# Both heads' probability tiles side by side in one tile, multiplied by the values and by the ones matrix in 256-column matmuls

## The edit

A probability tile now is 128 x 256 and holds both heads of one key tile. The loop over scores runs key tile by key tile, with both heads inside it. One chain of 256-column matmuls with the values and one with the ones matrix take the place of two each. The reciprocals and products of both heads stand behind the two chains. Both bias tables of a block are requested at its start. The 16 buffers of 128 columns become 8 of 256.

```diff
-        ptp = Rot(K.pool("ptp", [128, 128], BF16, 16))
+        ptp = Rot(K.pool("ptp", [128, 256], BF16, 8))
...
-                    for hh in range(2):
...
-                        for ti, tile in enumerate(alltiles):
+                    for ti, tile in enumerate(alltiles):
+                        pT2, pT2_b = ptp.next()
+                        pts[ti] = (pT2, pT2_b)
+                        for hh in range(2):
+                            R = slice(hh * 64, hh * 64 + 64)
+                            pTh = pT2[:, hh * 128:(hh + 1) * 128]
                             ps_, ps_b = K.ps()
                             P.op('pe', 'matmul', ps_[:, 0:N], lhsT=kT[R, tile * 128:(tile + 1) * 128], rhs=qT[R, q0:q0 + N],
                                  start=True, stop=True, r=[kT_b, qT_b], w=[ps_b])
...
+                    po, po_b = K.psacc()
+                    pd, pd_b = K.psacc()
+                    for ti, tile in enumerate(alltiles):
+                        pT2, pT2_b = pts[ti]
+                        P.op('pe', 'matmul', po[:, 0:256], lhsT=vT[:, tile, :], rhs=pT2[:, 0:256], start=(ti == 0), stop=(ti == nt_ - 1),
+                             r=[vT_b, pT2_b], w=[po_b], inc=(ti == nt_ - 1))
+                    for ti, tile in enumerate(alltiles):
+                        pT2, pT2_b = pts[ti]
+                        P.op('pe', 'matmul', pd[:, 0:256], lhsT=onesb[:], rhs=pT2[:, 0:256], start=(ti == 0), stop=(ti == nt_ - 1),
+                             r=[onesb_b, pT2_b], w=[pd_b], inc=(ti == nt_ - 1))
                     for hh in range(2):
                         R = slice(hh * 64, hh * 64 + 64)
-                        po, po_b = K.psacc()
-                        pd, pd_b = K.psacc()
...
-                        P.op('dve', 'reciprocal', out=rd[R, 0:N], in_=pd[R, 0:N], r=[pd_b], w=[rd_b])
+                        P.op('dve', 'reciprocal', out=rd[R, 0:N], in_=pd[R, Cc], r=[pd_b], w=[rd_b])
```

More of the change, by code:

```diff
@@ L706, in na_layer @@
                     alltiles = list(tiles) + ([24, 25] if cls is not None else [])
+                    assert N == 128
                     pts = {}
-                    bts = {}
-                    for hh in range(2):
-                        R = slice(hh * 64, hh * 64 + 64)
-                        hd = 2 * c + hh
-                        if cls is not None:
+                    bt3s = {}
+                    if cls is not None:
+                        for hh in range(2):
                             bt, bt_b = big.next()
                             bt3 = bt[:].rearrange("p c t -> p (c t)")[:, 0:nloc * 128].rearrange("p (t q) -> p t q", q=128)
-                            P.dma('sp', 'dma_start', out=bt3, in_=btab[cls, hd, 0:nloc].rearrange("t k q -> k t q"), w=[bt_b])
-                        for ti, tile in enumerate(alltiles):
+                            P.dma('sp', 'dma_start', out=bt3, in_=btab[cls, 2 * c + hh, 0:nloc].rearrange("t k q -> k t q"), w=[bt_b])
+                            bt3s[hh] = (bt3, bt_b)
+                    nt_ = len(alltiles)
+                    for ti, tile in enumerate(alltiles):
+                        pT2, pT2_b = ptp.next()
+                        pts[ti] = (pT2, pT2_b)
+                        for hh in range(2):
+                            R = slice(hh * 64, hh * 64 + 64)
+                            pTh = pT2[:, hh * 128:(hh + 1) * 128]
                             ps_, ps_b = K.ps()
@@ L719, in na_layer @@
                                  start=True, stop=True, r=[kT_b, qT_b], w=[ps_b])
-                            pT, pT_b = ptp.next()
-                            pts[(hh, ti)] = (pT, pT_b)
                             if cls is not None and ti < nloc:
+                                bt3, bt_b = bt3s[hh]
                                 ssb, ssb_b = t512.next()
@@ L725, in na_layer @@
                                      in1=bt3[:, ti, :], op0=ALU.mult, op1=ALU.add, r=[ps_b, bt_b], w=[ssb_b])
-                                P.op('act', 'activation', out=pT[:, 0:N], in_=ssb[:, 0:N], func=AF.Exp, r=[ssb_b], w=[pT_b])
+                                P.op('act', 'activation', out=pTh, in_=ssb[:, 0:N], func=AF.Exp, r=[ssb_b], w=[pT2_b])
                             else:
-                                P.op('act', 'activation', out=pT[:, 0:N], in_=ps_[:, 0:N], func=AF.Exp, scale=0.125,
-                                     r=[ps_b], w=[pT_b])
+                                P.op('act', 'activation', out=pTh, in_=ps_[:, 0:N], func=AF.Exp, scale=0.125,
+                                     r=[ps_b], w=[pT2_b])
@@ L730, in na_layer @@
                     for hh in range(2):
                         R = slice(hh * 64, hh * 64 + 64)
-                        po, po_b = K.psacc()
-                        pd, pd_b = K.psacc()
[L734 to L743, removed]
+                        Cc = slice(hh * 128, (hh + 1) * 128)
                         rd, rd_b = t512.next()
-                        P.op('dve', 'reciprocal', out=rd[R, 0:N], in_=pd[R, 0:N], r=[pd_b], w=[rd_b])
+                        P.op('dve', 'reciprocal', out=rd[R, 0:N], in_=pd[R, Cc], r=[pd_b], w=[rd_b])
@@ L746, in na_layer @@
                         oo, oo_b = t512.next()
-                        P.op('dve', 'tensor_tensor', out=oo[R, 0:N], in0=po[R, 0:N], in1=rd[R, 0:N], op=ALU.mult,
+                        P.op('dve', 'tensor_tensor', out=oo[R, 0:N], in0=po[R, Cc], in1=rd[R, 0:N], op=ALU.mult,
                              r=[po_b, rd_b], w=[oo_b])
```

## The computation

```python
s_loc = jnp.einsum('bnqhd,bnkhd->bhnqk', qr, kr).astype(F32) * scale
s_loc = s_loc + rpb_flat[:, bidx_r].astype(F32)[None]
s_loc = jnp.where(mask[None, None], s_loc, NEG_INF)
s_ctx = jnp.einsum('bnqhd,bchd->bhnqc', qr, k_ctx).astype(F32) * scale
p = jax.nn.softmax(jnp.concatenate([s_loc, s_ctx], axis=-1), axis=-1).astype(v.dtype)
return (jnp.einsum('bhnqk,bnkhd->bnqhd', p[..., :n_loc], vr)
        + jnp.einsum('bhnqc,bchd->bnqhd', p[..., n_loc:], v_ctx))
```

## The kernel as it stood

| | |
|---|---|
| time, median of 2 runs | 9258.7 us (9228.55 to 9288.85) |
| the profiled execution's own time; its span | 9225.56 us; 9224.0 us |
| attention stage of the slowest core, from the trace | 2197 to 3646 us, 1449 us |
| in it: PE, DVE, ACT busy | 786.3, 876.6, 436.6 us |
| one chunk of it (2920 to 3104.3 us): matmuls, granted clock | 744, 0.57 |
| a context block: from one first reciprocal to the next (2937.33, 2940.94, 2944.62 us) | 3.61 and 3.68 us |

### One profiled run, no edit

How to read it: one execution, slowest core, us unless ns; L and a number is a source line. 1 busy time by engine, 2 the same in 40 slices (tenths; PEclk the granted TensorE clock), 3 DMA queues, 4 the chain that set the end, 5 groups by cost and what they waited for, 6 DMA issues and landing times.

```text
span 9224.0 us, 122368 instructions; the slowest of 8 cores (9190.6 to 9224.0 us)
## 1 busy us (share of the span) xinstructions
PE 5256.6 (57%) x32790; PEld 3472.2 (38%) x32960; DVE 3449.2 (37%) x6779; ACT 2447.8 (27%) x5895; POOL 1526.3 (17%) x1408
## 2 busy tenths in 40 slices
PE   2777744776555555778556444455333467776444
PEld 2346633433433444434444222222111353465334
DVE  1331133223556665221111455566555113311333
ACT  0440122332322332232222222222222334401221
POOL 1100011000000001200000345455444221000110
PEclk5888877887555556889778666666565788888776
DMA  9431110444222222335222222222121214311101
GB/s 169 62 61 42 51 41 32 83 105 103 77 77 77 81 77 76 67 76 110 55 51 64 70 72 79 74 62 67 67 74 67 94 52 61 63 43 49 42 30 55
DMA packets 925470, 636.46 MB, mean 69 GB/s; under 512 B 321536, under 2 KB 884864, under 8 KB 912512
## 3 DMA queue, kind: packets, MB, share of 16 engines
q1 hardware_dynamic: 545856, 397.04, 14.4%
q0 software_dynamic: 181184, 107.76, 8.8%
q10 hardware_dynamic: 197760, 123.81, 4.3%
HBM read 512.25 MB, written 217.58 MB: 79 GB/s over the span
## 4 chain that ended last, share of the span: by engine, by line
PE 44%; DVE 19%; ACT 12%; issue 11%; DMA 10%; POOL 3%; DVEq 1%; ACTq 1%; SPq 0%; POOLq 0%
PE ps L183 44%; DVE t L183 7%; DVE arena L183 6%; ACT arena L183 5%; DVE big L183 4%; DMA bigb<-XBC_d 3%; ACT big L183 3%; POOL arena L183 2%; DVE stat L183 2%; DMA arena<-ada_w 1%; ACT t L183 1%; DMA ZT_d<-bigb 1%; POOL big L183 1%; ACT L183 1%; DVEq L180 1%
## 5 line engine op out<-in xcount | busy, mean ns | idle before, releaser
L183 PE MATMUL ps<-arena 128*128 128x512 bf16 (+3 forms) x11542 | 2088.5, 327 | 1215.1 <-DVE arena L183 416.9
L183 PEld LDWEIGHTS ps<-arena 128*128 128x128 bf16 (+1 forms) x11712 | 1055.9, 103 | 2511.3 <-issue 1727.6
L183 PE MATMUL ps<-bigb,arena 128*128 128x256 bf16 x8928 | 1096.0, 287 | 752.5 <-DVE bigb L183 437.1
L183 PEld LDWEIGHTS ps<-bigb,arena 128*128 128x128 bf16 x8928 | 903.1, 102 | 937.9 <-issue 786.3
L183 PE MATMUL ps<-big,cst_sb 128*128 128x256 f32 x1728 | 553.8, 491 | 598.5 <-ACT big L183 582.3
L183 PEld LDWEIGHTS ps<-big,cst_sb 128*128 128x128 f32 x1728 | 431.5, 256 | 712.9 <-issue 628.6
L183 PE MATMUL ps<-arena,cst_sb 128*128 128x512 f32 x768 | 586.0, 869 | 144.8 <-POOL arena L183 131.8
L183 POOL TENSOR_TENSOR X<-X,t 128x256 f32<-128x256 f32 x384 | 278.8, 726 | 2150.9 <-DVE t L183 2122.6
L183 POOL TENSOR_TENSOR arena<-t,cst_sb 128x512 f32<-128x512 f32 x384 | 460.1, 1212 | 544.3 <-PE ps L183 331.3
L183 ACT ACTIVATE t<-ps,PV 128x256 f32<-128x256 f32 x576 | 260.7, 471 | 1045.9 <-PE ps L183 1045.9
L183 DVE TENSOR_TENSOR arena<-arena 128x512 bf16<-128x512 f32 x384 | 447.4, 1184 | 150.7 <-ACT arena L183 142.9
(11 more groups left out here) (86 smaller groups left out, 5871.4 us busy)
## 6 DMA issues: line engine op xcount, KB each, us to landing
big<-btab SPq DMA_DIRECT2D x192, 320.0 KB, 3.6
arena<-ada_w POOLq DMA_DIRECT2D x24, 1024.0 KB, 11.7
arena<-conv_w_in POOLq DMA_DIRECT2D x96, 256.0 KB, 6.3
C_d<-t ACTq DMA_DIRECT2D x192, 128.0 KB, 1.8
big<-C_d SPq DMA_DIRECT2D x24, 1024.0 KB, 6.3
bigb<-XT_d SPq DMA_DIRECT2D x48, 512.0 KB, 3.6
YF_d<-big SPq DMA_DIRECT2D x24, 1024.0 KB, 5.1
big<-YF_d SPq DMA_DIRECT2D x24, 1024.0 KB, 4.8
```

Source lines behind the costliest of these rows:

```text
L183: ins = getattr(eng, fn[0])(*fn[1], **fn[2])
```

## Expected

TensorE and VectorE taking turns were taken to bound latent blocks (8.71 us): reciprocal 1.49 us later (1.43 mean), 0.4 back in scores, net 1.0 us x 128, about 130 us slower, 9390 us, range 9330 to 9460.

## Timing with the edit

The edit cost 2.8% of the run time.

The kernel became slower: 9535.67 us median of 11 runs against 9280.38 us of 10, a ratio of 1.0285 with an interval of 1.0236 to 1.0334, or about 264 us (0.0285 x 9280.38). The forecast was 1.4% slower, 9390 us, in a range to 9460.

The account below looks back on a forecast made before the run.

Parts of the forecast that it names:

- no columns saved, so no time on TensorE: Latent-block value and ones matmuls: half the instructions, same columns, 0.213 us per 256-column matmul, still 2.98 us for both heads.
- the common completion: Latent blocks: no denominator completes before the last, so VectorE's first reciprocal comes 1.49 us later with 7 tiles.
- the scores: Latent-block scores: VectorE's two idle gaps of about 0.39 us close with tiles outermost, giving 0.4 us back.
- tail and context blocks: VectorE's 3.82 us tail in latent blocks stays; context blocks, paced by six VectorE operations (about 3.7 us), don't change.
- The sum: Latent blocks: later reciprocal less the gain in scores, net 1.0 us for each of 128, about 130 us.
- The rival, TensorE's clock: Follow-up's rival, latent blocks: the extra 0.79 us is TensorE's, from the lower granted clock; ratio stays 1.028; no chance given.

## Review

### Why the prediction was wrong

**The main cause.** The stage of attention grew from 1441.5 to 1688.4 us (medians of 8 cores), 247 us of the 264 us that the ratio of 1.0285 stands for. Two causes share it: VectorE's first reciprocal now waits for the matmuls of both heads, and ScalarE waits for itself, since the kernel's own dependency tracking takes the two halves of a tile for one buffer. Each was switched by itself, with the changed order of the scores in all four kernels:

| stage, us | halves tracked apart | tile tracked as one |
|---|---|---|
| a pair of 128-column chains for each head | 1422.6 | 1582.5 |
| one pair of 256-column chains for both heads | 1584.6 | 1688.4 |

The wide (256-column) chains alone cost 162 us, the tracking of the tile as one buffer alone 160 us. Together they cost 266 us and not 322, since part of the waiting for exponentials runs beside the longer value chain: in a 7-tile block the tracking added 1.26 us between the first value matmul and the first ones matmul with narrow (128-column) chains (0.88 to 2.14) and 0.77 us with wide ones (1.47 to 2.24).

**Right: no columns saved, so no time on TensorE.** The forecast read that seven 128-column matmuls 0.74 us apart are bound by columns at 1.2 GHz. In the changed kernel seven 256-column ones with a last of 0.42 us take 1.70 us, (1.70 - 0.42) / 6 = 0.213 us apart, against 0.106 for 128 columns. The Trainium skill (TensorE: Matmul & The Clock Gate, Back-to-back issue gap) gives N / 1.2 ns for the gap of isolated matmuls of N columns at the lower clock, 107 and 213 ns. The traces agree, at a granted clock of 0.50 in both blocks. The Trainium skill (Perfetto Trace Analysis, Matmuls) also says that larger matmuls are more efficient than smaller ones when possible. Here they weren't: at either width the spacing was that of the columns alone, so there was no weight load left to hide.

**Right: the common completion.** The forecast was 1.49 us more until a 7-tile block's first reciprocal, since head 1's matmuls no longer hide under head 0's work on VectorE. With the halves tracked apart it was 1.47 us, in the mean of all 7-tile blocks (1.93 to 3.40 us from the first matmul of the chains to the reciprocal), and the change cost 143 us in the stage; the forecast for the whole change was 130. Issuing the denominators first, with all matmuls still wide, brought the stage to 1428.8 us, 156 less. So it isn't the wide matmul that costs but what waits for its end.

**Right in direction: the scores.** The forecast took 0.4 us back from VectorE's gaps in every latent block. In the changed kernel the scores of 7-tile blocks took 2.70 us for 3.03 in the mean, 0.33 less, but those of 6-tile blocks, a quarter of all, 2.27 for 2.32. With a pair of 128-column chains for each head again and the halves tracked apart, the stage gained only 18.9 us: a 7-tile block got 0.19 us shorter, since the value chain gave back 0.16 us (0.88 us to the first ones matmul for 0.72), and a 6-tile block 0.18 us longer.

**Right: tail and context blocks.** The part from the first reciprocal to the next block's scores took 3.85 us before and after in the mean of the 7-tile blocks, and context blocks still followed each other by 3.68 us.

**The step that failed: what the changed loop does to ScalarE.** The sum had no term for it. The forecast let the value chain start 0.4 us earlier and run through. But the two heads' exponentials now write halves of one tile that the kernel tracks as one buffer, and this kernel makes an engine wait for its own earlier write to a buffer. Before, two exponentials in a row never shared one. Their spacing went from about 0.21 us ((1.16 - 0.305) / 4, five in 1.16 us) to 0.31 us ((3.11 - 0.30) / 9, ten in 3.11 us); the first line is of the kernel before, the second of the changed one:

```profile
2988.12 1.16 ACT L183 ACTIVATE ptp<-t 128x128 bf16<-128x128 f32 x5 [5.24 <-DVE t L183]
...
2981.04 3.11 ACT L183 ACTIVATE ptp<-t 128x128 bf16<-128x128 f32 x10 [6.36 <-DVE t L183]
```

In a 7-tile block the last value matmuls waited for them, and the ones chain started 2.24 us after the first value matmul instead of the 1.49 us of seven column-bound matmuls: 0.75 us a block. Giving each half its own tracking, with nothing else changed, put the spacing back to 0.22 us and took 104 us off the stage, 0.81 us for each of 128 latent blocks. This term, left out, is 104 of the 134 us by which the forecast of 130 us fell short of 264. Of the other 30, 13 are the rest of the stage (143 us where 130 was forecast) and 17 lie outside it.

**The rival, TensorE's clock.** The granted clock of the stage fell from 0.57 to 0.52 on core 5 (0.51 on core 4), which could have explained the extra. It doesn't. With wide chains and the halves apart it was 0.56, and the stage still 143 us longer than before. With narrow chains and the tile tracked as one it was 0.52, but all of the loss stood in front of the ones chain (2.14 us for 0.88), where the value matmuls wait for ScalarE; the matmuls behind it kept their time (1.21 us to the reciprocal in both). And the four cores that were given a lower clock in the changed kernel's profiled execution (0.706 to 0.713 over their whole span, the others 0.720 to 0.723) had the same stage length, 1687.5 to 1689.7 us.

### What to carry to other kernels

Before two results are put into one tile or one accumulation, see which later operation now waits for both: a chain that hid under the other half's follow-up work comes onto the path at full length, even if no engine has more to do. Then go through the dependency tracking: writes to two parts of one tracked buffer wait for each other, on the same engine too, so track the parts apart. Where the first consumer needs only one of two chains, issue that chain first.

### What the runs showed of the hardware

An exponential that waits for the one just before it on its own engine starts later than one that doesn't. In the changed kernel's row of ten above, head 1's exponentials started 0.38 to 0.40 us after head 0's of 0.29 to 0.31 us, so 0.09 us after their end; the next one, which goes to another tile, started 0.22 us later, inside head 1's of 0.31 us. With the halves tracked apart the ten biased ones started 0.20 to 0.27 us apart, and the four that read PSUM 0.15 to 0.16 us apart at 0.26 to 0.29 us each: neighbours that don't wait overlap. And this stage, whose path goes through VectorE and ScalarE as much as TensorE, kept its length within 0.4% across cores whose whole-span clocks differed by 2%, while the kernel's times around it moved by more than 1%; for an effect in one stage, the stage's own length was the sharper measure.
